# A second weight buffer for the HGRN heads, and two PSUM banks in the mLSTM chunk loop

### Which function is being tuned?

```python
proj = jnp.dot(h, w_in) + b_in                    # h: (B, T, 1024)
hq, hf, hi, hz, mu, mz, mo, mi, mf = jnp.split(proj, SPLIT_IDX, axis=-1)
f = lb + (1.0 - lb) * jax.nn.sigmoid(hf)          # 8 heads of 128
o_h, S_new = _hgrn2(qh, log(f), vh, S_h, chunk)
y_h = _head_rms(o_h, hgrn_norm_g) * jax.nn.silu(hz)
...
# mLSTM, 4 heads of 256, one step of the scan over chunks:
s = jnp.einsum('bthd,bjhd->btjh', qc, kc) * Dm
num = inter[..., None] * jnp.einsum('bthk,bhkv->bthv', qc, C) + jnp.einsum('btjh,bjhv->bthv', s, vc)
den = inter * jnp.einsum('bthk,bhk->bth', qc, nv) + jnp.sum(s, axis=2)
h = num / jnp.maximum(jnp.abs(den), jnp.exp(-m_t))[..., None]
C_new = dec[..., None, None] * C + jnp.einsum('bjh,bjhk,bjhv->bhkv', wC, kc, vc)
n_new = dec[..., None] * nv + jnp.einsum('bjh,bjhk->bhk', wC, kc)
```

### What does the change do?

The HGRN weights get a second buffer, `wh2_t`, and head h takes buffer h mod 2; the room for it in the arena comes from two tiles that nothing used (`f_t3`, `f_gz`) and from free space. In the mLSTM chunk loop, the output and normaliser column of chunks 1 and 3 of a group go to `bS` in place of `bO`; `bU` stays single. Both changes alter the dependences that the list scheduler sees, so it orders both phases anew.

```diff
-        f_G = AR.alloc(128, (512,), F32); f_t3 = AR.alloc(128, (512,), F32); f_eG = AR.alloc(128, (512,), F32)
-        f_ez = AR.alloc(128, (512,), F32); f_sg = AR.alloc(128, (512,), F32); f_gz = AR.alloc(128, (512,), F32)
+        f_G = AR.alloc(128, (512,), F32); f_eG = AR.alloc(128, (512,), F32)
+        f_ez = AR.alloc(128, (512,), F32); f_sg = AR.alloc(128, (512,), F32)
+        wh2_t = AR.alloc(128, (4096,), BF16)
...
-        wh = Tl(wbuf.ap[:, 0:4096].rearrange("p (k s c) -> p k s c", k=8, s=4))
-        wh.r = wbuf.r
+        wh_a = Tl(wbuf.ap[:, 0:4096].rearrange("p (k s c) -> p k s c", k=8, s=4))
+        wh_a.r = wbuf.r
+        wh_b = Tl(wh2_t.ap.rearrange("p (k s c) -> p k s c", k=8, s=4))
+        wh_b.r = wh2_t.r
+        whs = [wh_a, wh_b]
...
         def h_stage1(h, tok0, T, go):
+            wh = whs[h % 2]
...
-                DMAC(lambda e: e.dma_start(out=wbuf.ap[:, 0:4096], in_=w_hd[h]), w=[wh])
+                DMAC(lambda e: e.dma_start(out=wh.ap.rearrange("p k s c -> p (k s c)"), in_=w_hd[h]), w=[wh])
...
                 for i in range(4):
                     ci = ci0 + i
                     c0 = i * 128
+                    bN = bO if i % 2 == 0 else bS
...
-                    MM([lambda e, i=i: e.matmul(bO.ap[:, 0:257], lhsT=STm4.ap[:, i, :], rhs=vext4.ap[:, i, 0:257], start=True, stop=False)] +
...
+                    MM([lambda e, i=i, bN=bN: e.matmul(bN.ap[:, 0:257], lhsT=STm4.ap[:, i, :], rhs=vext4.ap[:, i, 0:257], start=True, stop=False)] +
...
-                       [lambda e, i=i, kc=kc: e.matmul(bO.ap[:, 300 + kc:301 + kc], lhsT=kp4.ap[:, i, kc * 128:(kc + 1) * 128], rhs=vext4.ap[:, i, 256:257],
...
+                       [lambda e, i=i, kc=kc, bN=bN: e.matmul(bN.ap[:, 300 + kc:301 + kc], lhsT=kp4.ap[:, i, kc * 128:(kc + 1) * 128], rhs=vext4.ap[:, i, 256:257],
...
-                    DVE(lambda e, i=i: e.tensor_copy(out=sm8.ap[:, 12 + i:13 + i], in_=bO.ap[:, 256:257]), r=[bO], w=[sm8]); yield
+                    DVE(lambda e, i=i, bN=bN: e.tensor_copy(out=sm8.ap[:, 12 + i:13 + i], in_=bN.ap[:, 256:257]), r=[bN], w=[sm8]); yield
```

More of the change, by code:

```diff
@@ L970, in m_stage2 @@
                     c0 = i * 128
+                    bN = bO if i % 2 == 0 else bS
                     ACT(lambda e, ci=ci: e.activation(out=Cgb.ap, in_=Cst.ap, func=AF.Copy, scale=gbc.ap[:, ci, hm:hm + 1]), r=[Cst, gbc], w=[Cgb]); yield
-                    MM([lambda e, i=i: e.matmul(bO.ap[:, 0:257], lhsT=STm4.ap[:, i, :], rhs=vext4.ap[:, i, 0:257], start=True, stop=False)] +
-                       [lambda e, kc=kc, c0=c0: e.matmul(bO.ap[:, 0:257], lhsT=qT.ap[:, kc, c0:c0 + 128], rhs=Cgb.ap[:, kc, :], start=False, stop=(kc == 1))
-                        for kc in range(2)], r=[STm4, vext4, qT, Cgb], w=[bO]); yield
+                    MM([lambda e, i=i, bN=bN: e.matmul(bN.ap[:, 0:257], lhsT=STm4.ap[:, i, :], rhs=vext4.ap[:, i, 0:257], start=True, stop=False)] +
+                       [lambda e, kc=kc, c0=c0, bN=bN: e.matmul(bN.ap[:, 0:257], lhsT=qT.ap[:, kc, c0:c0 + 128], rhs=Cgb.ap[:, kc, :], start=False, stop=(kc == 1))
+                        for kc in range(2)], r=[STm4, vext4, qT, Cgb], w=[bN]); yield
@@ L975, in m_stage2 @@
                     MM([lambda e, i=i, kc=kc: e.matmul(bU.ap[:, kc * 256:(kc + 1) * 256], lhsT=kp4.ap[:, i, kc * 128:(kc + 1) * 128], rhs=vext4.ap[:, i, 0:256],
                                                        start=True, stop=True) for kc in range(2)] +
-                       [lambda e, i=i, kc=kc: e.matmul(bO.ap[:, 300 + kc:301 + kc], lhsT=kp4.ap[:, i, kc * 128:(kc + 1) * 128], rhs=vext4.ap[:, i, 256:257],
-                                                       start=True, stop=True) for kc in range(2)], r=[kp4, vext4], w=[bU, bO]); yield
@@ L979, in m_stage2 @@
-                    DVE(lambda e, i=i: e.tensor_tensor(out=ho4.ap[:, i, :], in0=bO.ap[:, 0:256], in1=so4.ap[:, i, :], op=ALU.mult), r=[bO, so4], w=[ho4]); yield
-                    DVE(lambda e, i=i: e.tensor_copy(out=sm8.ap[:, 12 + i:13 + i], in_=bO.ap[:, 256:257]), r=[bO], w=[sm8]); yield
+                       [lambda e, i=i, kc=kc, bN=bN: e.matmul(bN.ap[:, 300 + kc:301 + kc], lhsT=kp4.ap[:, i, kc * 128:(kc + 1) * 128], rhs=vext4.ap[:, i, 256:257],
+                                                              start=True, stop=True) for kc in range(2)], r=[kp4, vext4], w=[bU, bN]); yield
@@ L981, in m_stage2 @@
+                    DVE(lambda e, i=i, bN=bN: e.tensor_tensor(out=ho4.ap[:, i, :], in0=bN.ap[:, 0:256], in1=so4.ap[:, i, :], op=ALU.mult), r=[bN, so4], w=[ho4]); yield
+                    DVE(lambda e, i=i, bN=bN: e.tensor_copy(out=sm8.ap[:, 12 + i:13 + i], in_=bN.ap[:, 256:257]), r=[bN], w=[sm8]); yield
                     DVE(lambda e, ci=ci: e.scalar_tensor_tensor(out=Cst.ap[:, :, 0:256], in0=Cst.ap[:, :, 0:256], scalar=gbc.ap[:, ci, hm:hm + 1],
                                                                 in1=bU.ap.rearrange("p (a b) -> p a b", a=2), op0=ALU.mult, op1=ALU.add), r=[Cst, gbc, bU], w=[Cst]); yield
-                    DVE(lambda e, ci=ci: e.scalar_tensor_tensor(out=Cst.ap[:, :, 256], in0=Cst.ap[:, :, 256], scalar=gbc.ap[:, ci, hm:hm + 1],
-                                                                in1=bO.ap[:, 300:302], op0=ALU.mult, op1=ALU.add), r=[Cst, gbc, bO], w=[Cst]); yield
+                    DVE(lambda e, ci=ci, bN=bN: e.scalar_tensor_tensor(out=Cst.ap[:, :, 256], in0=Cst.ap[:, :, 256], scalar=gbc.ap[:, ci, hm:hm + 1],
+                                                                       in1=bN.ap[:, 300:302], op0=ALU.mult, op1=ALU.add), r=[Cst, gbc, bN], w=[Cst]); yield
```

### Where does the old version spend its time?

The page is one execution under the profiler, slowest core; times in us unless marked ns, Lnnn a source line. Parts: engine busy times, 40 slices in busy tenths (PEclk is TensorE's granted clock), DMA queues, the critical chain, the costliest instruction groups (busy, mean ns, idle before and its releaser), DMA issues.

```text
span 1620.2 us, 24928 instructions; the slowest of 8 cores (1596.7 to 1620.2 us)
## 1 busy us (share of the span) xinstructions
PE 1013.0 (63%) x6737; PEld 554.7 (34%) x6737; DVE 941.2 (58%) x2002; ACT 809.7 (50%) x1831; POOL 27.1 (2%) x65
## 2 busy tenths in 40 slices
PE   2431977787687686176736675476737675325997
PEld 1121544544454452133413343133423343101443
DVE  5073677877777783325655556465665556521554
ACT  2053767766776674156635565266645565210221
POOL 1000000000000000000000000000000000000000
PEclk9555888988897797587857786587767776555999
DMA  6734022221313111200045100640035100445343
GB/s 125 130 104 98 2 56 54 67 67 29 81 53 81 29 53 29 44 1 1 1 54 150 54 0 1 111 145 0 1 56 154 48 1 1 131 139 82 118 156 130
DMA packets 73167, 106.78 MB, mean 66 GB/s; under 512 B 5778, under 2 KB 57607, under 8 KB 71496
## 3 DMA queue, kind: packets, MB, share of 16 engines
q1 hardware_dynamic: 67528, 78.95, 16.0%
q0 software_dynamic: 5504, 26.23, 10.4%
HBM read 95.73 MB, written 35.67 MB: 81 GB/s over the span
## 4 chain that ended last, share of the span: by engine, by line
PE 37%; DVE 25%; issue 13%; ACT 11%; DMA 11%; SPq 2%; DVEq 1%; ACTq 0%; POOLq 0%; POOL 0%
DVE arena L541 3%; PE bA L576 3%; DMA hT<-w_out 2%; DMA arena<-sn 2%; PE bC L1120 2%; PE bD L1120 2%; DVE arena L981 2%; DMA arena<-w_ada 2%; PE bC L882 2%; PE bC L835 2%; PE bB L1120 2%; PE bA L1120 2%; PE bA L832 2%; PE bD L582 2%; DMA arena<-xp 2%
## 5 line engine op out<-in xcount | busy, mean ns | idle before, releaser
L971 ACT ACTIVATE arena<-arena,gbc 128x514 bf16<-128x514 f32 x64 | 46.1, 721 | 119.2 <-POOL arena L954 64.7
L1125 ACT ACTIVATE arena<-arena 128x1024 bf16<-128x1024 f32 (+1 forms) x17 | 18.0, 1056 | 148.1 <-DVE arena L1124 148.1
L576 PE MATMUL bA<-hT,wbuf 128*128 128x512 bf16 (+1 forms) x320 | 76.8, 390 | 22.0 <-DMA wbuf<-w_h 21.0
L576 PE MATMUL bC<-hT,wbuf 128*128 128x512 bf16 (+1 forms) x320 | 72.3, 374 | 10.8 <-DVE arena L541 10.5
L972 PE MATMUL bO<-arena 128*128 128x257 bf16 x64 | 22.7, 355 | 88.3 <-DVE arena L541 58.4
L541 DVE SCALAR_TENSOR_TENSOR arena<-bC,P,arena 128x512 bf16<-128x512 f32 (+1 forms) x60 | 39.2, 654 | 58.5 <-ACT arena L540 37.7
L981 DVE SCALAR_TENSOR_TENSOR arena<-arena,gbc,bU 128x512 f32<-128x512 f32 x64 | 47.8, 747 | 43.2 <-PE bO L977 38.7
L540 ACT ACTIVATE arena<-arena 128x512 f32<-128x512 f32 (+1 forms) x120 | 66.6, 555 | 10.5 <-ACT arena L539 0.4
L539 ACT ACTIVATE arena<-arena 128x512 f32<-128x512 f32 (+1 forms) x120 | 66.5, 554 | 9.2 <-ACT arena L538 0.4
L582 PE MATMUL bD<-wbuf,hT 128*128 128x128 bf16 (+1 forms) x1088 | 69.2, 222 | 1.5 <-DVE arena L611 1.5
L1040 ACT ACTIVATE arena<-arena,gbc 128x512 bf16<-128x512 f32 x64 | 44.4, 719 | 49.8 <-DMA arena<-sC 33.2
(11 more groups left out here) (370 smaller groups left out, 2660.7 us busy)
## 6 DMA issues: line engine op xcount, KB each, us to landing
arena<-xp SPq DMA_DIRECT2D x32, 512.0 KB
arena<-sC SPq DMA_DIRECT2D x64, 256.0 KB
oCs<-arena SPq DMA_DIRECT2D x64, 256.0 KB
wbuf<-w_h POOLq DMA_DIRECT2D x8, 1024.0 KB, 9.0
ohs<-arena SPq DMA_DIRECT2D x8, 1024.0 KB
yp<-arena SPq DMA_DIRECT2D x16, 512.0 KB
arena<-w_ada POOLq DMA_DIRECT2D x8, 768.0 KB, 8.8
wbuf<-w_m POOLq DMA_DIRECT2D x4, 1536.0 KB, 17.8
```

Of the source, the lines that this page charges most:

```text
L576: MM([lambda e, k=k, bank=bank, s_i=s_i: e.matmul(bank.ap[:, 0:T], lhsT=wh.ap[:, k, s_i, :], rhs=hT.ap[:, k, tok0:tok0 + T], start=(k == 0 ...
L971: ACT(lambda e, ci=ci: e.activation(out=Cgb.ap, in_=Cst.ap, func=AF.Copy, scale=gbc.ap[:, ci, hm:hm + 1]), r=[Cst, gbc], w=[Cgb]); yield
```

### What were the times without the change?

| | us |
|---|---|
| time, median of 2 runs | 1621.05 (1619.18 to 1622.93) |
| profiled execution, its own time | 1621.73 |
| span of its slowest core | 1620.2 |
| PE busy (share of the span) | 1013.0 (63%) |
| DVE busy | 941.2 (58%) |
| ACT busy | 809.7 (50%) |
| DMA queue of the GpSimd transfers (q0), share of 16 engines | 10.4% |

### What happened to the run time?

The kernel after takes 1601.7 us (median of 11 runs) against 1627.11 us for the kernel before (10 runs, taken beside them). The kernel is faster by 1.2%, some 19 us of the 1621.05 us that the forecast started from. The forecast was 1586 us (2.2% less), with 1564 to 1610 us as its range.

The account below looks back on a forecast made before the run. No single engine was taken to bound the HGRN phase (DVE busiest, 87% away from head boundaries); 1621 us less 33 us at seven boundaries and 2 us from the banks gave 1586 us, 8 times in 10 within 1564 to 1610.

Parts of the forecast that it names:

- the sum: Whole kernel: 1621 us less 33 us at HGRN head boundaries and 2 us from mLSTM banks, giving 1586 us.
- the 33 us for the boundaries: HGRN head boundaries: DVE 87% busy throughout makes a head 51.7 us, 4.7 us less, at seven boundaries, about 33 us.
- The bank step: mLSTM chunk loop: alternating `bO` and `bS` brings little, as the next chunk's matmul waits for ACT's scaled state; 2 us net.
- the way to the other side: Scores wait behind `bS` readers, 3 us for each of 16 groups; boundaries fill half (16 us): 1653 us; slower by over 2%: 0.03.

### Why was the prediction right and where it was wrong?

The change made the kernel faster by 1.2%, ratio 0.988 (0.9833 to 0.9927), and the whole of it, within the intervals, comes from the second HGRN weight buffer: with the buffer alone the ratio is 0.9846 (0.9784 to 0.9908), with the mLSTM banks alone 0.9973 (0.9937 to 1.001). The main cause is the new order of instructions that the buffer lets the list scheduler choose, and not the earlier load: with the buffer in place and the loads early, but every engine kept to its old order, the HGRN phase takes 480.3 us against 479.2 us before and the ratio is 0.9981 (0.9945 to 1.0018); with the new order it takes 457.6 us. No run has the new order with one buffer, and none could: in it both heads' weights are in use at once.

- **"Faster" and the phase were right; the size was not.** The forecast put the gain at the seven boundaries between HGRN heads, where the old head's second stages ran without the new head's projections. That is where it is: the new head's first matmul comes 1.3 us after the start of the old head's last `v` projection in place of 13.2 us, and two heads overlap for 38 us. The measured 1601.7 us lies in the range of 1564 to 1610, but the forecast of 2.2% was nearly twice the measured 1.2%, and a gain of over 2%, which it held the likeliest (0.52), did not come.
- **The wait was named wrongly, though the sum did not use it.** The forecast let the boundary begin with the late load: issued at 261.89 us, first matmul 12.0 us later. It then argued that the old second stages have to be done in any case, so that not these 12 us but the DVE time left idle could be won; that part was right. The load held nothing up: it had landed at 270.85 us, and the matmul at 273.91 stood in TensorE's order behind the old sample group's state update, which waited for DVE. At all seven boundaries the weights had landed 1.5 to 2.6 us before TensorE came to its wait for them, and in the profile before no matmul but the first of the phase is put down to a weight load; this could have been read beforehand. With the loads issued early and the order kept, the phase gained nothing (480.3 us). The forecast did not name the scheduler's new order as what brings the gain in this phase.
- **The term that failed is the 33 us for the boundaries.** It took the DVE share of one stretch of a head (87% of 36 us) as the pace of a whole head with two buffers, 4.7 us saved for each of seven boundaries. Measured: 57.0 us a head before, 54.0 us after, 2.9 us saved, and 21.3 us in the phase. The share of DVE rose from 78% to 82% and not to 87%. The 87% had been the best part of the head: there DVE had second-stage work of one group and first-stage work of the next at hand, and until 296.9 us of 282.0 to 318.3 also work of the old head's sample group. Over whole heads the new order holds 82%, and with the sample groups left out altogether 80%, so leaving them out does not bring the 87% back. In six heads of the kernel after DVE is idle 57.9 us, and no single wait makes up most of it: the longest are 10.4 us in 4 waits put down to TensorE (the bias of `v`, L611) and 10.5 us in 11 put down to ACT (L607). One gap with a clear cause, of a kind that took 4.8 us in 4 waits, is this one of the kernel after:

```profile
302.33 0.28 ACT L657 ACTIVATE arena<-bO 128x128 f32<-128x128 f32 x1
302.51 0.20 ACT L657 ACTIVATION_READ_ACCUMULATOR arena<-bO 128x1 f32 x1
302.80 0.21 ACT L659 ACTIVATE sm<-sm 128x4 f32<-128x4 f32 x1
302.91 0.29 ACT L655 ACTIVATE Sbf<-arena 128x128 bf16<-128x128 f32 x1
303.11 0.19 ACT L660 ACTIVATE sm<-sm 128x4 f32<-128x4 f32 x1
303.30 1.70 DVE L645 SCALAR_TENSOR_TENSOR arena<-arena,bU 128x128 f32<-128x128 f32 x4 [2.14 <-ACT sm L660]
```

  DVE's state update (L645) overwrites the state that ACT's small copy (L655) still has to read, and that copy stands in ACT's order behind the squares of the norm (L657); DVE is idle 2.14 us. The trace names L660 as the releaser, which ends at 303.30, just as the update starts; by the reads and writes it is L655, which ends at 303.20. That such hand-offs in a fixed order make up the missing 12 us (33 forecast, 21.3 measured) is argued and not shown: no run took one of them away, and why the heads stop at 82% stays open.
- **The bank step was right.** The forecast read that the scaled state of the recurrence, which ACT writes and the next chunk's matmul needs, ends 0.47 us later than the last reader of the bank, and gave 2 us. The wait instructions on TensorE's queue in the trace before bear it out: 32 chunks waited 81.4 us for ACT's scaled state, and the bank's reader added 2.0 us in four of them; the 11.7 us that the profile puts down to that reader are nearly all the wait for ACT. With the banks alone the matmuls still wait for the scaled state (95.0 us in one core's profile), and the time falls by at most 0.6% and rises by at most 0.1%.
- **Of the way to the other side, one half came near.** The forecast's way to a slower kernel wanted the boundaries to fill only half as well, at 16 us; the 21.3 us lie nearer to that than to 33. It also wanted the next group's scores to be held up by the shared bank, at about 3 us for each of 16 groups. With the banks alone the whole kernel is not slower by more than 0.1%.

What also stays open is whether the banks are worth nothing or a few microseconds: their ratio of 0.9973 is 4 us, its interval reaches from 10 us gained to 2 us lost, and the mLSTM phase, in one and the same order, ran 758 to 773 us over the cores in one execution and 764 to 786 us in another.

### What carries over to other kernels?

In a kernel whose order is fixed when it is built, a second buffer can pay through the order that it permits and not through the earlier load, as it did here: look at what stands ahead of the stalled instruction in its own engine's queue, and whether anything was ever released by the load, before pricing the load's latency. To size the gain, take the busy share of the loaded engine over whole periods, and treat the share of the best stretch as an upper bound that a new order need not reach. A bank freed earlier is worth only the gap to the next thing that the waiting matmul needs; where that is the recurrence itself, the wait stays. The releaser that a view names is a guess from what ended last: check that the waiting instruction reads or overwrites what the named one touches.

### What did the runs show of the hardware?

With the heads overlapped, the granted TensorE clock over six heads rose from 0.87 to 0.95, and the same matmuls took 252.40 us of PE time in place of 261.34. This is a by-product: on a core with the clock at 0.84 the same six heads took 274.46 us of PE time and yet 326.05 us in all, against 324.20 us at 0.95 and 341.87 us before the change. So 22 us of PE time more cost 1.9 us, in a phase where DVE is the busiest engine at 82%. The weight loads of the kernel before at a head's first matmul group, after the idle boundary, show the half clock directly:

```profile
274.31 0.15 PEld L576 LDWEIGHTS bA<-hT,wbuf 128*128 128x128 bf16 x1 [0.28 <-issue]
274.74 0.15 PEld L576 LDWEIGHTS bA<-hT,wbuf 128*128 128x128 bf16 x1 [0.28 <-issue]
```

They start 0.43 us apart, one for each 512-column matmul, at 1.2 GHz; at full clock a whole group of eight takes 1.89 us (at 283.75 us in the same trace). The Trainium skill, page "TensorE: Matmul & The Clock Gate", section "Wait — 56ns, not 53.3ns?", states 426.7 ns from start to start for 512 columns at the lower clock; the trace agrees.

The length of the mLSTM phase, in an unchanged order of instructions, differs by 15 us between the cores of one execution (758 to 773 us). A change worth less than about 10 us in that phase cannot be read from one profile of each kernel; it takes the times of many executions.
